# Routed tokens of an expert layer: row blocks in DRAM by indirect DMA in place of one-hot gather and combine matmuls

## The chip, the core and the metric

The kernel runs on one core of one Trainium2 chip, on its five engines: TensorE (PE in the profile; PEld is its weight load), VectorE (DVE), ScalarE (ACT), GpSimd (POOL) and SyncE (SP, which here only issues DMAs). Sixteen DMA engines move data between DRAM and SBUF. The metric is device time in microseconds, the median of the runs.

## The reference

One launch computes a two-layer encoder trunk over 256 tokens of 1024 columns in float32: per layer a token mixer, a cross-attention over 256 memory tokens, and a channel mixer, with an RMS norm ahead of each. The channel mixer of layer 0 is a dense SwiGLU; that of layer 1, the last work ahead of the final norm, sends each token to two of eight experts:

```python
def moe_swiglu(h, w_router, w_gu, w_down):
    t = h.reshape(b * s, d)
    logits = (t @ w_router).astype(jnp.float32)
    top_vals, top_idx = lax.top_k(logits, TOP_K)          # TOP_K = 2
    top_w = jax.nn.softmax(top_vals, axis=-1)
    gates = jnp.sum(jax.nn.one_hot(top_idx, N_EXPERTS, dtype=jnp.float32) * top_w[..., None], axis=1)
    out = jnp.zeros_like(t)
    for e in range(N_EXPERTS):                            # N_EXPERTS = 8
        out = out + gates[:, e:e + 1] * swiglu(t, w_gu[e], w_down[e])
    return out.reshape(b, s, d)
```

An expert's w_gu is 1024 x 7168 (gate and up halves), its w_down 3584 x 1024: 44 MB an expert, 352 MB in all.

## The kernel before

Products that must keep float32's precision are made of three passes over the fast float32r format: each operand is split in a high part (ScalarE copies it, `split_hi`, L339) and the rest (VectorE subtracts, `split_lo`, L344), and TensorE adds high x high, low x high and high x low. Weights arrive as pieces of 1 MB (128 x 2048 floats) in a ring of seven `raw` buffers; SP issues the load of a piece when the piece seven before it has been subtracted (`load`, `load_expert`, L373), and three pairs `w_hi`/`w_lo` hold split pieces until TensorE has used them (semaphore `used`).

Tokens lie on partitions in two tiles of 128 (`NT = 2`). For layer 1's experts, the router's logits give each token its two experts and gates, and a matmul with a triangle of ones gives each token its rank among an expert's tokens. Each expert has 128 slots; a second pass over all experts would follow if one had over 128 tokens, and here there is one pass.

The loop runs over the experts (`it`), and each engine has its own copy of it with an order written out by hand. TensorE's is, in seven chunks c of 512 hidden columns: `gate_up(c, 0)` and `gate_up(c, 1)`, two pieces each of twelve 128x512 matmuls (L1557 to L1559); `turn(c)`, four transposes of the product of silu(gate) and up (L1568); `down(c)`, two pieces of twelve matmuls (L1582 to L1584). A piece is used in TensorE's order: gate 0, up 0, gate 1, up 1, down 0, and so on, 42 in all.

Around it stand the steps that bring tokens to slots and back:
- `gather(r)` (L1518), between the last turn and the last down: 32 matmuls of `tok_hi`/`tok_lo` with the one-hot matrix `pick` make the next expert's tokens, transposed, in two banks; ScalarE (`gather_hi`, L738) and VectorE (`gather_lo`, L1164) split them into `xe_hi`, `xe_lo`.
- `pick` and `gpick` (gates in it) are made by VectorE; two transposes of `gpick` (L1602) give `place` (slot to token) and `gslot` (a slot's gate).
- The expert's result in banks 4 and 5 is scaled by `gslot` and split (`y_hi` on ScalarE, L778; `y_lo` on VectorE, L1244); `combine` (L1530), eight matmuls with `place` in the next round, puts it back in token order, and VectorE adds it to `res` (`add_combined`, L1174). A last combine and four adds follow the loop, then the final norm (L829) and the stores of the output.

The loop's order on ScalarE at an expert's end: split of the last pieces, `a_hi` of the last turn, `gather_hi`, splits of the next expert's first two pieces, eviction of y, split of the third. On VectorE: `a_lo` (L1197), `gather_lo`, and the same splits.

POOL issues loads of gains and small tensors (`load_gain`, L398) and makes the pooling windows (L443 to L452); after the gain load of the last norm it has no work.

## Time and profile before

| | us |
|---|---|
| median of 3 runs (lowest to highest) | 1658.89 (1657.49 to 1660.53) |
| the profiled execution, its span | 1657.5 |
| TensorE busy | 1575.0 (95%) |
| VectorE busy | 1301.0 (78%) |
| ScalarE busy | 1011.4 (61%) |
| POOL busy | 36.8 (2%) |

The profiled execution is one run of the program; its span reaches from the first to the last instruction. In the profile a line number is that of the printed kernel, and of a helper where a helper records the operation, as L344 for every `w_lo`. A timeline row with x4 merges four neighbours, and its duration is from the first's start to the last's end. A matmul's duration is its latency, longer than the step to the next matmul's start. The dense layer 0 and layer 1's mixer and attention fill the time up to some 635 us, the routing stands at 636 to 652 us, and the expert loop fills the rest but the last 16 us.

### The profile page before, as it was taken

To read this page: it belongs to the slowest core of one execution; us is meant where nothing else is said; L and a number is where in the kernel's file an instruction comes from. 1 tells how busy PE (TensorE), PEld (TensorE's weight loads), DVE (VectorE), ACT (ScalarE), POOL (GpSimd) and SP (SyncE) were. 2 spreads that over 40 slices of the span, in tenths; PEclk is the share of its full clock that TensorE was granted. 3 is DMA by queue.
4 is the path that set the end of the run, shared out by engine and by line. 5 is a ranking of instruction groups with operands and counts; after the bars stand their busy time and mean duration, and the time that the engine had idled before them with its cause. 6 is when DMAs were issued, how large, how long until landed. Compare 5 with 4: busy or idle time off the path is not lost.

```text
span 1657.5 us, 21942 instructions
## 1 busy us (share of the span) xinstructions
PE 1575.0 (95%) x8297; PEld 1355.9 (82%) x8297; DVE 1301.0 (78%) x1128; ACT 1011.4 (61%) x857; POOL 36.8 (2%) x54
## 2 busy tenths in 40 slices
PE   6897889999898887999999999999999999999997
PEld 6896769999897776888888888888888888888885
DVE  5987554445669556988988988988988988988987
ACT  5344443443454534777777677777777777777775
POOL 3200000000020000000000000000000000000000
PEclk9998999999999898999999999999999999999998
DMA  9653434565443332999999999999999999999993
GB/s 349 205 166 118 136 112 155 179 201 180 153 153 102 116 101 94 352 378 335 361 366 342 348 383 342 358 370 341 348 378 340 354 375 342 352 377 335 357 377 140
DMA packets 204304, 450.37 MB, mean 272 GB/s; under 512 B 7297, under 2 KB 32050, under 8 KB 204256
## 3 DMA queue, kind: packets, MB, share of 16 engines
q1 hardware_dynamic: 202416, 444.62, 75.4%
q0 software_dynamic: 1552, 3.96, 0.7%
q10 hardware_dynamic: 288, 1.12, 0.2%
q8 instruction: 34, 0.56, 0.1%
q14 instruction: 14, 0.11, 0.0%
HBM read 448.62 MB, written 1.05 MB: 271 GB/s over the span
## 4 chain that ended last, share of the span: by engine, by line
PE 91%; DVE 5%; ACT 2%; issue 1%; DMA 1%; SPq 0%; DVEq 0%; ACTq 0%
PE bank L1557 12%; PE bank L1559 12%; PE bank L1558 12%; PE bank L1582 6%; PE bank L1583 6%; PE bank L1584 6%; PE bank L1287 6%; PE bank L1288 6%; PE bank L1289 6%; PE bank L1568 1%; DVE z L909 1%; PE bank L1299 1%; PE bank L1301 1%; PE bank L1300 1%; DVE w_lo L344 1%; PE bank L1484 1%
## 5 line engine op out<-in xcount | busy, mean ns | idle before, releaser
L344 DVE TENSOR_TENSOR w_lo<-raw,w_hi 128x2048 fp32r<-128x2048 f32 (+1 forms) x422 | 961.4, 2287 | 253.4 <-ACT w_hi L339 252.4
L339 ACT ACTIVATE w_hi<-raw 128x2048 fp32r<-128x2048 f32 (+1 forms) x422 | 806.4, 1914 | 312.6 <-PE bank L1559 122.6
L1557 PE MATMUL bank<-w_hi,xe_hi 128*128 128x512 f32 x896 | 355.3, 396 | 0.1
L1559 PE MATMUL bank<-w_hi,xe_lo 128*128 128x512 f32 x896 | 350.2, 391 | 0.0
L1558 PE MATMUL bank<-w_lo,xe_hi 128*128 128x512 f32 x896 | 349.7, 390 | 0.0
L1287 PE MATMUL bank<-act_hi,w_hi 128*128 128x256 f32 x816 | 235.9, 289 | 8.0 <-issue 4.2
L1288 PE MATMUL bank<-act_lo,w_hi 128*128 128x256 f32 x816 | 234.4, 287 | 0.0
L1289 PE MATMUL bank<-act_hi,w_lo 128*128 128x256 f32 x816 | 234.2, 287 | 0.0
L1559 PEld LDWEIGHTS bank<-w_hi,xe_lo 128*128 128x128 f32 x896 | 168.6, 188 | 36.0
L1557 PEld LDWEIGHTS bank<-w_hi,xe_hi 128*128 128x128 f32 x896 | 168.7, 188 | 35.2 <-DVE w_lo L344 2.0
L1558 PEld LDWEIGHTS bank<-w_lo,xe_hi 128*128 128x128 f32 x896 | 168.7, 188 | 33.6
L1582 PE MATMUL bank<-w_hi,a_hi 128*128 128x512 f32 x448 | 174.9, 391 | 0.0
L1583 PE MATMUL bank<-w_lo,a_hi 128*128 128x512 f32 x448 | 174.5, 390 | 0.0
L1584 PE MATMUL bank<-w_hi,a_lo 128*128 128x512 f32 x448 | 174.4, 389 | 0.0
L1287 PEld LDWEIGHTS bank<-act_hi,w_hi 128*128 128x128 f32 x816 | 160.4, 197 | 9.8 <-DVE act_lo L839 4.6
L1288 PEld LDWEIGHTS bank<-act_lo,w_hi 128*128 128x128 f32 x816 | 160.3, 196 | 0.4
L1289 PEld LDWEIGHTS bank<-act_hi,w_lo 128*128 128x128 f32 x816 | 160.1, 196 | 0.0
L1584 PEld LDWEIGHTS bank<-w_hi,a_lo 128*128 128x128 f32 x448 | 84.1, 188 | 17.5
L1582 PEld LDWEIGHTS bank<-w_hi,a_hi 128*128 128x128 f32 x448 | 84.2, 188 | 17.3
L1583 PEld LDWEIGHTS bank<-w_lo,a_hi 128*128 128x128 f32 x448 | 84.2, 188 | 17.1
L909 DVE SCALAR_TENSOR_TENSOR z<-hpad,par,z 128x256 f32<-128x256 f32 x138 | 66.7, 548 | 0.4
L755 ACT ACTIVATE sil<-bank 128x512 f32<-128x512 f32 x56 | 33.5, 599 | 43.3 <-PE bank L1559 43.3
(248 smaller groups left out, 1409.2 us busy)
## 6 DMA issues: line engine op xcount, KB each, us to landing
raw<-in_w_gu_moe_dram SPq DMA_DIRECT2D x227, 1024.0 KB, 7.0
raw<-in_w_down_moe_dram SPq DMA_DIRECT2D x112, 1024.0 KB, 6.7
raw<-in_w_gu_dense_dram SPq DMA_DIRECT2D x22, 1024.0 KB, 5.1
raw<-in_w_in_dram SPq DMA_DIRECT2D x16, 1024.0 KB, 8.5
raw<-in_w_down_dense_dram SPq DMA_DIRECT2D x11, 1024.0 KB, 5.0
raw<-in_w_mem_kv_dram SPq DMA_DIRECT2D x8, 1024.0 KB, 5.8
raw<-in_w_out_dram SPq DMA_DIRECT2D x8, 1024.0 KB, 4.9
raw<-in_w_q_dram SPq DMA_DIRECT2D x8, 1024.0 KB, 5.1
```

Of the source, the lines that this page charges most:

```text
L339: nc.scalar.activation(w_hi[q % SPLIT][:, 0:n], raw[q % RAW][:, 0:n], ACT.Copy).then_inc(hi_done, 1)
L344: nc.vector.tensor_tensor(w_lo[q % SPLIT][:, 0:n], raw[q % RAW][:, 0:n], w_hi[q % SPLIT][:, 0:n].bitcast(F32), ALU.subtract).then_inc(lo_d ...
L909: ins = nc.vector.scalar_tensor_tensor(out=acc, in0=src, scalar=w, in1=acc, op0=ALU.mult, op1=ALU.add)
L1287: mm(dst, hi[:, k, cols], act_hi[:, k0 + k, :], start=begin, stop=False, skip_group_check=True)
L1288: mm(dst, hi[:, k, cols], act_lo[:, k0 + k, :], start=False, stop=False, skip_group_check=True)
L1289: ins = mm(dst, lo[:, k, cols], act_hi[:, k0 + k, :], start=False, stop=end, skip_group_check=True)
L1557: mm(dst, xe_hi[:, kk, :], hi[:, k, :], start=kk == 0, stop=False)
L1558: mm(dst, xe_hi[:, kk, :], lo[:, k, :], start=False, stop=False)
L1559: ins = mm(dst, xe_lo[:, kk, :], hi[:, k, :], start=False, stop=kk == KD - 1)
L1582: mm(bank[4 + o][:, :], ah, hi[:, k, w], start=begin, stop=False)
L1583: mm(bank[4 + o][:, :], ah, lo[:, k, w], start=False, stop=False)
L1584: ins = mm(bank[4 + o][:, :], al, hi[:, k, w], start=False, stop=end)
```

## The change

The one-hot matrices and what is made with them go: `tok_hi`/`tok_lo`, `pick`, `gpick`, `place`, `gslot`, gather's and combine's matmuls, `y_hi`/`y_lo`, and the adds. In their place stand two tensors in DRAM, `x_sorted` with 17 blocks of 128 rows and `y_sorted` with 16. VectorE works out for each token and each of its two choices j a row, 128 times the expert plus the rank (plus 7 x 128 more for a rank of 128 or over). POOL scatters the token rows by four indirect DMAs (two tiles, two choices) to `x_sorted` ahead of the loop, and after it fetches them by four more from `y_sorted` into `back`, which VectorE adds to `res` with the gates, four fused multiply-adds of 1024 columns. In the loop SP loads the next expert's block into `x_rows` behind piece 16, `gather` transposes it with eight transposes, and ScalarE copies the result to `y_rows` and issues its store, ahead of the third split of the next expert. All of `x_sorted` and half of `y_sorted` are filled with zeros by 25 DMAs on POOL behind the gain load of layer 1's first norm. `BLOCKS = 2 * E + 1` and `X_AT = 16` are new constants; the new tiles and semaphores are left out of the diff below, as are small edits (a removed iota constant, `norm`'s wait for one `added`, the removed `tok_hi` copy on ScalarE).

```diff
--- before.py
+++ after.py
@@ -356,11 +357,18 @@
                     sp.dma_start(v[:, :, :], mem[0].rearrange("(t p) d -> p t d", p=P)).then_inc(s_mem, 16)
                 load(sp, q, src, q - RAW + 1 if q >= RAW else None)
-            def expert_round(pass_pieces, e):
+            def load_rows(it):
+                sp.wait_ge(gathered, it * 2 + 2)
+                sp.dma_start(x_rows[:, :], x_sorted[bass.ds((it + 1) * SLOTS, SLOTS), :]).then_inc(x_in, 16)
+            def expert_round(pass_pieces, e, it):
                 for i in range(AHEAD_E, NE_PIECE):
                     load_expert(e, i, pass_pieces)
+                    if i == X_AT:
+                        load_rows(it)
                 nxt = (e + 1) % E
                 for i in range(AHEAD_E):
                     load_expert(nxt, NE_PIECE + i, pass_pieces)
@@ -455,9 +464,26 @@
                     load_gain(2)
                     load_gain(3)
                     load_gain(4)
+                    pool.wait_ge(zeros_set, 1)
+                    for r in range(BLOCKS + E):
+                        at, rows_of = (r, x_sorted) if r < BLOCKS else (r - BLOCKS + E, y_sorted)
+                        pool.dma_start(rows_of[at * SLOTS:(at + 1) * SLOTS, :].rearrange("p (a d) -> p a d", d=P),
+                                       zeros[:, :].rearrange("p (a d) -> p a d", a=1).broadcast_to([P, D // P, P])
+                                       ).then_inc(sorted_zeroed, 16)
                 else:
                     load_gain(6)
                     load_gain(7)
+            pool.wait_ge(sorted_zeroed, 16 * (BLOCKS + E))
+            pool.wait_ge(rows_known, 1)
+            for t in range(NT):
+                for j in range(2):
+                    pool.indirect_dma_start(x_sorted[:, :], bass.IndirectOffsetOnAxis(row[:, j, t, :], 0),
+                                            xn[:, t, :], None).then_inc(x_scattered, 16)
+            pool.wait_ge(y_all, 1)
+            for t in range(NT):
+                for j in range(2):
+                    pool.indirect_dma_start(back[:, j, t, :], None, y_sorted[:, :],
+                                            bass.IndirectOffsetOnAxis(row[:, j, t, :], 0)).then_inc(y_back[t], 16)
         @block.scalar
@@ -738,6 +763,9 @@
                     nc.scalar.activation(xe_hi[:, 4 * b:4 * b + 4, :], pair[1][b][:, :].rearrange("p (k s) -> p k s", k=4),
                                          ACT.Copy).then_inc(xe_hi_done, 1)
+            nc.scalar.activation(small[:, 39:40], eps_col, ACT.Copy).then_inc(y_stored, 16)
+            act.wait_ge(x_scattered, 16 * 2 * NT)
+            act.dma_start(x_rows[:, :], x_sorted[0:SLOTS, :]).then_inc(x_in, 16)
             gather_hi(0)
             act.wait_ge(routed, 1)
             n_pass = act.value_load(passes[0:1, 0:1], min_val=1, max_val=2)
@@ -774,11 +802,16 @@
                     gather_hi(it + 1)
                     hi(NE_PIECE, NE_PIECE + AHEAD_E - 1)
                     act.wait_ge(used, before + (MOE0 + NE_PIECE))
+                    act.wait_ge(y_stored, it * 16 + 16)
                     for b in range(2):
-                        nc.scalar.activation(y_hi[:, b * 512:(b + 1) * 512], bank[4 + b][:, :], ACT.Copy,
-                                             scale=gslot[:, 0:1]).then_inc(y_hi_done, 1)
+                        nc.scalar.activation(y_rows[:, b * 512:(b + 1) * 512], bank[4 + b][:, :],
+                                             ACT.Copy).then_inc(y_out, 1)
+                    act.wait_ge(y_out, it * 2 + 4)
+                    act.dma_start(y_sorted[bass.ds(it * SLOTS, SLOTS), :], y_rows[:, :]).then_inc(y_stored, 16)
                     hi(NE_PIECE + AHEAD_E - 1, NE_PIECE + AHEAD_E)
-            norm(7, last_adds=n_pass * (4 * E))
+            act.wait_ge(y_stored, n_pass * (16 * E) + 16)
+            nc.scalar.activation(small[:, 38:39], eps_col, ACT.Copy).then_inc(y_all, 1)
+            norm(7, last_adds=True)
         @block.vector
@@ -1119,44 +1152,27 @@
             dve.wait_ge(chain, last)
             nc.vector.tensor_tensor(mask[:, :, :], hot[:, 0, :, :], hot[:, 1, :, :], ALU.add).then_inc(masks, 1)
-            dve.wait_ge(tok_split, 1)
-            nc.vector.tensor_tensor(tok_lo[:, :, :], xn[:, :, :], tok_hi[:, :, :].bitcast(F32),
-                                    ALU.subtract).then_inc(tok_split, 1)
+            first_row = done(nc.vector.tensor_scalar(row0[:, :, :], idx[:, :, 0:2].rearrange("p t j -> p j t"),
+                                                     float(SLOTS), None, ALU.mult))
             dve.wait_ge(ranks, 1)
-            link(nc.vector.scalar_tensor_tensor(out=slot1[:, :, :],
-                                                in0=bank[6][:, 0:NT * E].rearrange("p (t e) -> p t e", t=NT),
-                                                scalar=1.0, in1=mask[:, :, :], op0=ALU.add, op1=ALU.mult))
...
+            in_order = bank[6][:, 0:NT * E].rearrange("p (j t e) -> p j t e", j=1, t=NT).broadcast_to([P, 2, NT, E])
+            link(nc.vector.tensor_tensor(hot_rank[:, :, :, :], in_order, hot[:, :, :, :], ALU.mult))
+            link(nc.vector.tensor_reduce(rank[:, :, :], hot_rank[:, :, :, :], AX.X, ALU.add))
+            dve.wait_ge(chain, first_row)
+            done(nc.vector.tensor_tensor(row0[:, :, :], row0[:, :, :], rank[:, :, :], ALU.add))
+            link(nc.vector.tensor_scalar(later[:, :, :], rank[:, :, :], float(SLOTS), float((E - 1) * SLOTS), ALU.is_ge,
+                                         ALU.mult))
+            nc.vector.tensor_tensor(row[:, :, :, 0], row0[:, :, :], later[:, :, :], ALU.add).then_inc(rows_known, 1)
             link(nc.vector.tensor_reduce(cnt[:, 0:1], bank[6][:, NT * E:(NT + 1) * E], AX.X, ALU.max))
             link(nc.vector.tensor_scalar(cnt[:, 1:2], cnt[:, 0:1], float(SLOTS), 1.0, ALU.is_gt, ALU.add))
             nc.vector.tensor_copy(passes[:, :], cnt[:, 1:2]).then_inc(routed, 1)
...
             dve.wait_ge(r_exp, 1)
             link(nc.vector.tensor_scalar(gw[:, 1, :, :], ex[:, :, :], 1.0, None, ALU.add))
             link(nc.vector.reciprocal(gw[:, 0, :, :], gw[:, 1, :, :]))
             link(nc.vector.tensor_tensor(gw[:, 1, :, :], ex[:, :, :], gw[:, 0, :, :], ALU.mult))
...
+            for b in range(2):
+                nc.vector.tensor_copy(y_rows[:, b:b + 1], eps_col).then_inc(y_out, 1)
             def gather_lo(r):
                 for b in range(2):
@@ -1197,35 +1206,13 @@
                         nc.vector.tensor_tensor(a_lo[c % 2][:, :], bank[6 + c % 2][:, :], a_hi[c % 2][:, :].bitcast(F32),
                                                 ALU.subtract).then_inc(m_alo, 1)
-                    def own_wait(k):
-                        dve.wait_ge(loop_chain, it * own + k)
-                    lo(AHEAD_E, 4)
-                    add_combined(it, 0)
-                    lo(4, 6)
-                    add_combined(it, 1)
+                    lo(AHEAD_E, 6)
                     product(0)
-                    nc.vector.tensor_copy(gcol[:, :, :], gate[:, :, bass.ds(it, 1)]).then_inc(loop_chain, 1)
-                    nc.vector.tensor_copy(rcol[:, :, :], rank[:, :, bass.ds(it + 1, 1)]).then_inc(loop_chain, 1)
...
                     lo(6, 8)
                     a_split(0)
                     lo(8, 10)
                     product(1)
                     lo(10, 12)
-                    dve.wait_ge(placed_t, it + 1)
-                    nc.vector.tensor_reduce(gslot[:, :], bank[7][:, 0:S], AX.X, ALU.add)
-                    nc.vector.tensor_scalar(place[:, :], bank[7][:, 0:S], 0.0, None, ALU.is_gt).then_inc(placed, 1)
                     for c in range(2, CE):
                         b = 6 * c - 2
                         lo(b + 2, b + 4)
@@ -1237,19 +1224,17 @@
                     lo(6 * CE - 2, 6 * CE)
                     a_split(CE - 1)
                     gather_lo(it + 1)
-                    lo(NE_PIECE, NE_PIECE + AHEAD_E - 1)
...
-                    lo(NE_PIECE + AHEAD_E - 1, NE_PIECE + AHEAD_E)
-            rounds = n_pass * E
-            add_combined(rounds, 0)
-            add_combined(rounds, 1, pair[0])
+                    lo(NE_PIECE, NE_PIECE + AHEAD_E)
+            for t in range(NT):
+                dve.wait_ge(y_back[t], 16 * 2)
+                for j in range(2):
+                    ins = nc.vector.scalar_tensor_tensor(out=res[:, t, :], in0=back[:, j, t, :], scalar=gw[:, j, t, :],
+                                                         in1=res[:, t, :], op0=ALU.mult, op1=ALU.add)
+                    if j == 0:
+                        link(ins)
+                ins.then_inc(added, 1)
+            dve.wait_ge(added, NT)
             for c in range(2):
-                dve.wait_ge(added, rounds * 4 + (3 + c))
                 last = square(res, c)
             dve.wait_ge(chain, last)
             norm(7)
@@ -1517,25 +1502,13 @@
             def gather(r):
-                pe.wait_ge(picked, r + 1)
+                pe.wait_ge(x_in, r * 16 + 16)
                 for k in range(KD):
-                    dst = pair[1][k // 4][:, (k % 4) * SLOTS:(k % 4 + 1) * SLOTS]
-                    for t in range(NT):
-                        cols = slice(k * P, (k + 1) * P)
-                        mm(dst, tok_hi[:, t, cols], pick[:, t, :], start=t == 0, stop=False)
-                        ins = mm(dst, tok_lo[:, t, cols], pick[:, t, :], start=False, stop=t == NT - 1)
+                    ins = nc.tensor.transpose(pair[1][k // 4][:, (k % 4) * SLOTS:(k % 4 + 1) * SLOTS],
+                                              x_rows[:, k * P:(k + 1) * P], ident)
                     if k % 4 == 3:
                         ins.then_inc(gathered, 1)
-            def combine(r, t, banks=bank[6:8]):
-                cols = slice(t * P, (t + 1) * P)
-                for b in range(2):
-                    w = slice(b * 512, (b + 1) * 512)
-                    mm(banks[b][:, :], place[:, cols], y_hi[:, w], start=True, stop=False)
-                    mm(banks[b][:, :], place[:, cols], y_lo[:, w], start=False, stop=True).then_inc(combined, 1)
-            pe.wait_ge(tok_split, 2)
             gather(0)
             pe.wait_ge(routed, 1)
             n_pass = pe.value_load(passes[0:1, 0:1], min_val=1, max_val=2)
@@ -1585,38 +1558,21 @@
                             ins.then_inc(used, 1)
                     gate_up(0, 0)
-                    pe.wait_ge(y_lo_done, it * 2 + 2)
-                    pe.wait_ge(placed, it + 1)
-                    combine(it, 0)
                     gate_up(0, 1)
-                    pe.wait_ge(added, it * 4 + 2)
-                    combine(it, 1)
                     gate_up(1, 0)
-                    pe.wait_ge(added, it * 4 + 4)
                     turn(0)
                     gate_up(1, 1)
+                    pe.wait_ge(y_out, it * 2 + 2)
                     down(0)
-                    pe.wait_ge(gpicked, it + 1)
-                    for t in range(NT):
-                        ins = nc.tensor.transpose(bank[7][:, t * P:(t + 1) * P], gpick[:, t, :], ident)
-                    ins.then_inc(placed_t, 1)
                     for c in range(2, CE):
                         pe.wait_ge(m_prod, it * CE + (c - 1))
                         gate_up(c, 0)
-                        if c == 2:
-                            pe.wait_ge(placed, it + 2)
                         turn(c - 1)
                         gate_up(c, 1)
                         down(c - 1)
                     turn(CE - 1)
                     gather(it + 1)
                     down(CE - 1)
-            rounds = n_pass * E
-            pe.wait_ge(y_lo_done, rounds * 2 + 2)
-            pe.wait_ge(placed, rounds + 1)
-            combine(rounds, 0)
-            combine(rounds, 1, pair[0])
```

## Rows read from the trace of the kernel before

**Rows 1.** The page: busy shares of the engines; GB/s in 40 slices of 41.4 us.
```profile
PE 1575.0 (95%) x8297; PEld 1355.9 (82%) x8297; DVE 1301.0 (78%) x1128; ACT 1011.4 (61%) x857; POOL 36.8 (2%) x54
GB/s 349 205 166 118 136 112 155 179 201 180 153 153 102 116 101 94 352 378 335 361 366 342 348 383 342 358 370 341 348 378 340 354 375 342 352 377 335 357 377 140
```
**Rows 2.** The page: the chain that ended last, by engine.
```profile
PE 91%; DVE 5%; ACT 2%; issue 1%; DMA 1%; SPq 0%; DVEq 0%; ACTq 0%
```
**Rows 3.** Waits, 700 to 1600 us: who for whom, us in total, times, longest.
```profile
PEld bank L1557 <- DVE w_lo L344: 1.8, 7, 0.3
```
**Rows 4.** Timeline ahead of the first expert: start us, us, engine, line, operation, [idle].
```profile
642.75 0.37 PE L1516 MATMUL bank<-mask,cst 128*128 128x8 f32 x2
643.90 0.17 DVE L1128 SCALAR_TENSOR_TENSOR slot<-bank,mask 128x16 f32<-128x16 f32 x1
...
645.24 0.45 PE L1525 MATMUL bank<-pick,tok_hi 128*128 128x128 f32 x1 [2.12 <-DVE pick L1137]
...
652.10 0.73 PE L1557 MATMUL bank<-w_hi,xe_hi 128*128 128x512 f32 x1
...
654.75 0.39 PE L1557 MATMUL bank<-w_hi,xe_hi 128*128 128x512 f32 x1
```
**Rows 5.** Windows: stretch, its length, TensorE busy us, granted clock, DMA share, GB/s.
```profile
650.00:655.00 5.00, 5.00 (x19) 0.53 0.00 0
```
**Rows 6.** Timeline at the end: TensorE's last down matmul, VectorE's last adds.
```profile
1641.54 0.39 PE L1584 MATMUL bank<-w_hi,a_lo 128*128 128x512 f32 x1
...
1647.27 2.48 DVE L1174 TENSOR_TENSOR res<-bank,res 128x512 f32<-128x512 f32 x4
```
**Rows 7.** Timeline from the first expert's last down matmul to the second's combine.
```profile
777.18 1.27 ACT L778 ACTIVATE y_hi<-bank,gslot 128x512 fp32r<-128x512 f32 x2 [0.80 <-PE bank L1584]
778.34 3.72 ACT L339 ACTIVATE w_hi<-raw 128x2048 fp32r<-128x2048 f32 x2
...
780.28 4.49 DVE L344 TENSOR_TENSOR w_lo<-raw,w_hi 128x2048 fp32r<-128x2048 f32 x2 [0.26 <-ACT w_hi L339]
...
782.42 0.39 PE L1535 MATMUL bank<-y_hi,place 128*128 128x512 f32 x1
...
783.10 0.39 PE L1536 MATMUL bank<-y_lo,place 128*128 128x512 f32 x1
```
**Rows 8.** Timeline at the first expert's last turn, the gather behind it, and a_split.
```profile
767.48 0.60 PE L1568 MATMUL bank<-cst,prod 128*128 128x128 f32 x4
767.83 0.30 PE L1525 MATMUL bank<-pick,tok_hi 128*128 128x128 f32 x1
...
768.11 0.60 ACT L763 ACTIVATE a_hi<-bank 128x512 fp32r<-128x512 f32 x1 [1.24 <-PE bank L1568]
...
769.11 0.68 DVE L1197 TENSOR_TENSOR a_lo<-bank,a_hi 128x512 fp32r<-128x512 f32 x1
...
771.44 0.44 PE L1582 MATMUL bank<-w_hi,a_hi 128*128 128x512 f32 x1
```
**Rows 9.** Timeline: issues of DMAs on POOL and on ScalarE's queue.
```profile
18.71 0.98 POOL L424 DMA_DIRECT2D wr<-in_w_router_dram  x1
...
444.83 0.53 POOL L398 DMA_DIRECT2D gain<-in_xattn_norm_g_dram  x1 [198.22 <-DVE xn L829]
...
0.74 0.42 ACTq L465 DMA_DIRECT2D cst<-in_table_dram  x1
```
**Rows 10.** DMA issues: tensors, queue, count, KB each, median us to landing.
```profile
raw<-in_w_gu_moe_dram SPq DMA_DIRECT2D x227, 1024.0 KB, 7.0
...
gain<-in_ffn_norm_g_dram POOLq DMA_DIRECT2D x2, 512.0 KB, 4.2
...
out_dram<-xn SPq DMA_DIRECT2D x2, 512.0 KB, 2.7
```
**Rows 11.** Windows: one expert, 60 us of it; per engine busy us, clock, DMA, GB/s.
```profile
891.40:1014.93 123.53, 123.52 (x577) 102.65 (x576) 110.17 (x73) 89.71 (x60) 0.00 (x0) 1.00 0.98 358
950.00:1010.00 60.00, 60.00 (x274) 49.68 (x273) 52.78 (x29) 44.88 (x30) 0.00 (x0) 1.00 1.02 380
```

95 lines of the change are left out of this document (26 added, 69 removed).

## Prediction

> **What bounds the kernel now.** I read the page's busy shares and slices first, then the chain that ended last, then the waits, and last the timelines at the three places that the change touches. TensorE is busy 95% of the span and carries 91% of the chain [rows 1, 2]; the DMA slices stand at 335 to 383 GB/s from 660 us to the end, so the weight stream runs close behind it [rows 1]. From 700 to 1600 us TensorE's weight loads waited for a split weight 1.8 us in all [rows 3], and no wait is put to a DMA. The expert loop runs from 652.10 to 1641.93 us (the last matmul's 1641.54 + 0.39) [rows 4, 6], 989.8 us; less the 1.2 us that its first six matmuls lose at the granted clock of 0.5, the lower of the two levels [rows 5], (988.6)/8 = 123.6 us an expert. A 128x512 matmul takes 0.227 us from start to start (three steps in 782.42 to 783.10) [rows 7]; 504 of them are 114.3 us, so 9.3 us an expert is other TensorE work: gather, combine, place and seven turns. That is what the change cuts, and two new stretches of waiting, ahead of the loop and behind it, are what it adds.
>
> **In the loop, removed from TensorE.** The 32 gather matmuls take 767.83 to 771.44 = 3.61 us [rows 8]. The eight combine matmuls take 8 x 0.227 = 1.81 us. The two place transposes cost what transposes cost in the turn row: four in 0.60 us, the last one 0.27 long, so 0.11 us each, 0.22 us [rows 8]. Sum 5.64 us an expert.
>
> **In the loop, added to TensorE.** Eight transposes of x_rows, 8 x 0.11 = 0.88 us. They end at 767.83 + 0.88 = 768.71, but the down projection behind them needs a_lo, which VectorE starts at 769.11 and ends at 769.79 [rows 8]; that work does not get earlier, as a_hi waits for the turn and a_lo for the last weight split of the expert. The old gather hid it. So TensorE waits until about 769.85 and the gather's place shrinks from 3.61 to 2.02 us: 1.59 us saved, not 2.73. Without this stall it would be 1.1 us more. Net 1.59 + 1.81 + 0.22 = 3.62 us.
>
> A second stall comes at the next expert's third piece. After the last down matmul ScalarE evicts y in two steps (1.16 us from 777.18 to 778.34) and only then converts that piece (1.9 us), and VectorE subtracts it (2.29 of the 4.49 us pair, done 782.57), 0.75 us ahead of the matmuls that begin behind combine at 783.33 [rows 7]. The change takes the 0.91 us of combine out and puts ScalarE's wait for its own eviction and its DMA issue in between; an issue on ScalarE's queue took 0.42 us [rows 9]. 0.75 - 0.91 - 0.42 = -0.58: about 0.6 us of waiting at each of seven boundaries. Range 0.2 (the issue costs nothing) to 1 us. Loop: 8 x 3.62 - 7 x 0.6 = 24.8 us saved.
>
> At no price: VectorE's adds, picks, gslot, place and y_lo (it is off the path, and its splits only get earlier); x_rows' load, issued on SP after piece 16, half an expert before its use (SP's next weight loads are queued behind its wait for the last gather, long over); down(0)'s wait for y_out, long over. If x_rows' cover were gone it would cost one 512 KB landing, 3 to 4 us an expert.
>
> **The weight stream behind it.** A load is issued when the piece seven before has been subtracted; seven pieces of twelve matmuls are 7 x 2.72 = 19.1 us, less 1.9 and 2.3 for the splits leaves 15 us, and a 1 MB gate/up load lands after 7.0 us [rows 10]: 8 us to spare. The new period, 123.6 - 3.1 = 120.5 us, must move 42 MB of weights and two 512 KB row blocks, 45.09e6 B: 374 GB/s. The trace shows 358 over one whole expert and 380 over 60 us within one [rows 11]. So 380 is reached with no wait, and I take the stream as hidden; the bounds are 358 and something above 380. That stretch is one of a core that runs alone [rows 11]. The Trainium skill's page DMA: Bandwidth & Descriptors (Where 436 GB/s comes from) puts the limit of HBM transfers at about 358 GB/s a core, and by that rule the loop could not shrink at all; the row speaks against it here, and I carry it as the rival below.
>
> **Ahead of the loop.** Now: ranks' last matmul ends at 643.12, the old chain of small VectorE steps goes from 643.90 to the gather at 645.24, the gather runs at a granted clock of 0.5, and the first expert matmul starts at 652.10 [rows 4, 5]. With tok_lo gone the new chain starts at 643.15 and takes about as long per step, 1.1 us for five: rows known at 644.2. POOL then issues four indirect DMAs. The trace has no indirect one; the nearest issue rows are 0.53 us (128 descriptors) and 0.98 us (1024 small ones) [rows 9]. I take 1.0, nearer to the second since an index is read for each row; bounds 0.53 and 2.0 (twice the dearest row). Four scatters are 2.1 MB, 5.5 us at 380 GB/s, and a 512 KB DMA lands 2.7 to 4.2 us after its issue [rows 10]; the last is issued at 647.2 to 648.2 and lands by about 651.6. Then ScalarE's load of x_rows, 0.1 + 3.8 us: 655.5. Four transposes at the lower clock (0.2 us each, as the gather's of now), xe_hi and xe_lo (0.6 and 0.7, as a_hi and a_lo) put the first expert matmul at 657.9, 5.8 us later. TensorE sits idle for 12 us before it, so more matmuls run at the lower clock than the six of now: from 652.10 to 654.75 [rows 4] they lost 1.2 us, and twice that is 1.3 us more. Sum 7.1 us; ends 3.5 us (0.53 and 2.7 throughout) and 16 us (2.0 each and 6 us a landing).
>
> **Behind the loop.** Now: last matmul ends 1641.93, y_hi, y_lo, eight combines and four adds (2.48 us together) end at 1649.75, and the span ends 7.8 us later at 1657.5 [rows 6]. Changed: eviction to 1643.2, store issue 0.42 and landing 2.7 (as the output rows') to 1645.9, ScalarE's signal 0.2, POOL's first gather at 1646.2. Four gathers are 2.1 MB again: the first lands after 4.0, each further one 1.4 us later, so 1650.2, 1651.6, 1653.0, 1654.4. Token tile 0's two fused adds of 1024 columns (2 x 1.25 by the four 512-wide adds) end at 1654.2, tile 1's at 1656.9, and 7.8 us of norm and output follow: 1664.7. Sum 7.2 us; ends 4 and 15 us, by the same bounds.
>
> **The zero fill.** 25 DMAs on POOL, 13 MB in 512 B pieces, behind the gain load whose issue ended at 246.6 us. POOL's next work is the load at 444.83, before which it idled 198 us; 25 x 0.98 = 25 us of issue fits [rows 9]. In those slices the stream moves 112 to 201 GB/s of the 380 that it can [rows 1]. Price 0; if the cover failed, 13.1e6 B / 380e3 = 34 us at most.
>
> **Sum.** 1657.5 - 24.8 + 7.1 + 7.2 = 1647.0 us for the profiled execution. It lies 1.4 us under the median of the runs, so 1648.4 us.
>
> **Rivals.**
> *The weight stream becomes the bound (slower).* For: the boundary, where TensorE now uses no weights for 5.6 us an expert, is where the stream catches up. Against: 380 GB/s for 60 us without a wait. Its price: at rate r the loop takes 8 x 45.09e3/r. The 14.3 us at the ends are eaten up when the period is 121.8 us, r = 370; below 369 it is slower. At 358, as an expert moves now, 126.0 us: 1657.5 + 8 x 2.4 + 14.3 + 1.4 = 1692. At 368 (between), 1664. By the page's 358 it would be this 1692.
> *Indirect DMAs are dear.* 2 us an issue and late landings, 16 + 15 us at the ends: 1657.5 - 24.8 + 31 + 1.4 = 1665. For: no row shows one. Against: 1024 descriptors cost 0.98 us.
> *No stall takes the gather's place.* If a_lo and the third piece come earlier than I read, the loop saves 8 x 4.76 = 38 us: 1635. Against: a_lo's 769.11 depends on nothing that the change moves.
> *The zero fill is not hidden,* up to 34 us, when the dense stage's stream has no spare: 1660 to 1680. Its slices say otherwise.
> That the change does not do what it says is not one: with one pass, as now, each expert's block is read whole.
>
> **Chances.** Forecast 0.55 (1642 to 1656), no stall 0.10, dear indirect DMAs 0.17 (a fifth of it still faster, the rest about half the same, half slower), stream-bound 0.13 (part of it between 1656 and 1662), zero fill 0.05. A measurement here tells about 0.2%, 3.3 us, from no change. So faster 0.68, same 0.15, slower 0.17. The range 1636 to 1665 leaves out the far end of the stream rival and of the zero fill and the lowest of the no-stall case, some 2 in 10.
>
> **What would show it.** In the changed profile: a wait of TensorE's down matmuls on a_lo of 1.1 us at each expert's end, one on w_lo of about 0.6 us at the third piece, and a period near 120.5 us; the first expert matmul near 658; about 22.8 us from the last matmul to the end. If TensorE, ScalarE or VectorE wait for a raw load or x_rows in the loop, the stream rival holds; if dense-stage matmuls move, the zero fill does. I am wrong if the indirect DMAs take POOL more than 2 us each or land later than 8 us, or if TensorE stalls at the boundary for more than 4 us.

## The result, and the profile after

The changed kernel takes 1654.9 us (median), the kernel before 1658.8 us in the same comparison: a ratio of 0.9973, interval 0.9964 to 0.9982. It is faster, by 3.9 us where 10.5 were forecast. The profiled execution has a span of 1651.6 us, 5.9 us under that of before; 2.2 us of this are its start: VectorE copies the logits at 637.43 us where the profile before has 639.62, ahead of everything that the change touches but the zero fill. In the fourteen profiles of this study that copy comes at 635.97 to 640.22 us, in no order by kernel. So I count from it, and by the parts of the forecast's sum:

| part | forecast | measured |
|---|---|---|
| loop, the half clock at its start left out | -24.8 | -23.4 |
| ahead of the loop, its half clock included | +7.1 | +8.4 |
| behind the loop, last matmul to the end | +7.2 | +11.2 |
| sum | -10.5 | -3.8 |

The loop went from 989.8 to 968.0 us (first expert matmul 656.70, the last one ends at 1624.72). The busy shares and slices of the page after (a bracket such as [rows 1] names the rows of the kernel before to set beside them):

```profile
PE 1530.1 (93%) x7993; PEld 1311.3 (79%) x7993; DVE 1255.1 (76%) x1005; ACT 1007.3 (61%) x858; POOL 68.2 (4%) x88
GB/s 348 207 179 118 124 119 332 318 200 179 153 154 102 117 100 153 307 368 373 374 389 351 377 390 347 390 377 359 380 384 352 394 374 352 393 371 360 390 372 114
```
TensorE lost 45 us of work; the span lost only 6. The two slices of 332 and 318 GB/s are the zero fill. In the loop the slices now reach 394 GB/s. The waits of TensorE from 650 to 1660 us (who for whom; us in total, times, longest) [rows 3]:

```profile
PE bank L1507 <- DMA x_rows<-x_sorted: 13.2, 1, 13.2
PE bank L1555 <- DVE a_lo L1206: 7.8, 8, 1.0
PE bank L1530 <- DVE w_lo L345: 4.8, 7, 0.7
PE bank L1530 <- DVE xe_lo L1180: 0.6, 1, 0.6
```
The first row is the new stretch ahead of the loop; the second and third are the two stalls that the forecast named, on a_lo at each expert's end (0.97 us) and at the third piece of the next (0.69 us). Both can be seen in the timeline from the first expert's last turn to the second's third piece [rows 7, 8]:

```profile
771.80 1.04 PE L1507 MATMUL bank<-cst,x_rows 128*128 128x128 f32 x8
...
773.01 0.68 DVE L1206 TENSOR_TENSOR a_lo<-bank,a_hi 128x512 fp32r<-128x512 f32 x1
...
773.82 0.49 PE L1555 MATMUL bank<-w_hi,a_hi 128*128 128x512 f32 x1 [0.98 <-DVE a_lo L1206]
...
779.68 1.09 ACT L807 ACTIVATE y_rows<-bank 128x512 f32<-128x512 f32 x2 [0.88 <-PE bank L1557]
780.95 0.38 ACTq L810 DMA_DIRECT2D y_sorted<-y_rows  x1
...
781.43 3.72 ACT L340 ACTIVATE w_hi<-raw 128x2048 fp32r<-128x2048 f32 x2 [0.66 <-ACT y_rows L807]
...
785.73 0.50 PE L1530 MATMUL bank<-w_hi,xe_hi 128*128 128x512 f32 x1 [0.72 <-DVE w_lo L345]
```
Between its eviction and the split of the third piece ScalarE stands 0.66 us: 0.18 us until the store's issue begins, 0.38 us of issue, 0.10 us to the split. TensorE then waits 0.72 us at that piece. Ahead of the loop [rows 4], the timeline, and the windows there (stretch, length, busy time of TensorE, its weight load, VectorE, ScalarE and GpSimd, then granted clock, DMA share and GB/s) [rows 5]:

```profile
641.69 0.16 DVE L1165 TENSOR_TENSOR row<-row,later 128x4 uint32<-128x4 f32 x1
...
642.74 1.05 POOL L480 DMA_INDIRECT x_sorted<-xn,row  x1 [10.67 <-DVE row L1165]
644.09 1.00 POOL L480 DMA_INDIRECT x_sorted<-xn,row  x1 [0.30 <-issue]
...
646.66 0.96 POOL L480 DMA_INDIRECT x_sorted<-xn,row  x1 [0.30 <-issue]
650.69 0.33 ACTq L768 DMA_DIRECT2D x_rows<-x_sorted  x1
654.08 1.97 PE L1507 MATMUL bank<-cst,x_rows 128*128 128x128 f32 x8 [13.15 <-DMA x_rows<-x_sorted]
...
656.70 0.79 PE L1530 MATMUL bank<-w_hi,xe_hi 128*128 128x512 f32 x1 [0.65 <-DVE xe_lo L1180]
```
```profile
655.00:660.00 5.00, 4.35 (x13) 3.28 (x13) 1.38 (x2) 1.19 (x2) 0.00 (x0) 0.50 0.00 2
660.00:665.00 5.00, 5.00 (x18) 3.96 (x17) 0.83 (x1) 1.92 (x1) 0.00 (x0) 0.72 0.00 0
```
An indirect DMA keeps GpSimd for 0.96 to 1.05 us and the next begins 0.30 us later. From the logits' copy to the first expert matmul it is 19.3 us where it was 12.5, and the first 14 matmul steps (from one matmul's start to the next) take mostly 0.427 us, at the lower clock (1.2 GHz), in place of 0.227: 2.9 us lost where the kernel before lost 1.3 in six. The table moves these 1.6 us from the loop to the part ahead of it. Behind the loop [rows 6]:

```profile
1624.33 0.39 PE L1557 MATMUL bank<-w_hi,a_lo 128*128 128x512 f32 x1
1624.84 1.09 ACT L807 ACTIVATE y_rows<-bank 128x512 f32<-128x512 f32 x2 [0.88 <-PE bank L1557]
1626.09 0.34 ACTq L810 DMA_DIRECT2D y_sorted<-y_rows  x1
1626.53 1.91 ACT L340 ACTIVATE w_hi<-raw 128x2048 fp32r<-128x2048 f32 x1 [0.61 <-ACT y_rows L807]
1628.47 2.29 DVE L345 TENSOR_TENSOR w_lo<-raw,w_hi 128x2048 fp32r<-128x2048 f32 x1 [2.19 <-ACT w_hi L340]
1628.74 0.20 ACT L813 ACTIVATE small<-small 128x1 f32<-128x1 f32 x1 [0.30 <-DMA y_sorted<-y_rows]
...
1629.21 2.42 POOL L485 DMA_INDIRECT back<-y_sorted,row  x1 [981.59 <-ACT small L813]
...
1631.94 0.96 POOL L485 DMA_INDIRECT back<-y_sorted,row  x1 [0.30 <-issue]
...
1634.45 0.94 POOL L485 DMA_INDIRECT back<-y_sorted,row  x1 [0.30 <-issue]
1637.47 5.21 DVE L1231 SCALAR_TENSOR_TENSOR res<-back,gw,res 128x1024 f32<-128x1024 f32 x4 [6.70 <-DMA back<-y_sorted,row]
```
The store and GpSimd's start come as forecast, but the first gather takes 2.42 us, two and a half times what the others take, and the adds end 18.0 us behind the last matmul where 15.0 were forecast.

Theory 1 was at this point: the loop saves what the forecast said, and the ends cost 19.6 us in place of 14.3. The rivals: the weight stream holds the loop (theory 2), the zero fill costs the dense stage time (theory 3).

### The profile page after: what moved, and what is told of

The parts are those of the page before. It is cut to its first block, busy times and chain, and to the rows that moved or that the text cites. A ratio compares the mean times of both kernels' runs of the same rounds, so it can differ in the third digit from the quotient of the medians.

```text
span 1651.6 us, 21235 instructions
## 1 busy us (share of the span) xinstructions
PE 1530.1 (93%) x7993; PEld 1311.3 (79%) x7993; DVE 1255.1 (76%) x1005; ACT 1007.3 (61%) x858; POOL 68.2 (4%) x88
## 4 chain that ended last, share of the span: by engine, by line
issue 60%; PE 31%; DVE 5%; ACT 1%; DMA 1%; POOL 0%; POOLq 0%; SPq 0%; DVEq 0%; ACTq 0%
PE bank L1272 6%; PE bank L1273 6%; PE bank L1274 5%; DVE z L942 1%; PE bank L1284 1%; PE bank L1286 1%; PE bank L1285 1%; DVE w_lo L345 1%; PE bank L1469 1%; PE bank L1468 1%; PE bank L1253 1%; PE bank L1470 1%; PE bank L1367 1%; PE bank L1432 1%; PE bank L1446 1%
## 5 line engine op out<-in xcount | busy, mean ns | idle before, releaser
L1273 PE MATMUL bank<-act_lo,w_hi 128*128 128x256 f32 x816 | 233.4, 286 | 0.0
L1272 PEld LDWEIGHTS bank<-act_hi,w_hi 128*128 128x128 f32 x816 | 159.2, 195 | 10.1 <-DVE act_lo L872 4.8
```

Of the source, the lines that this page charges most:

```text
L1272: mm(dst, hi[:, k, cols], act_hi[:, k0 + k, :], start=begin, stop=False, skip_group_check=True)
L1273: mm(dst, hi[:, k, cols], act_lo[:, k0 + k, :], start=False, stop=False, skip_group_check=True)
```

## The experiments

**The two stalls, one at a time.** First, the third split ahead of the store, `store_late`:

```diff
+                    hi(NE_PIECE + AHEAD_E - 1, NE_PIECE + AHEAD_E)
                     act.wait_ge(y_out, it * 2 + 4)
                     act.dma_start(y_sorted[bass.ds(it * SLOTS, SLOTS), :], y_rows[:, :]).then_inc(y_stored, 16)
-                    hi(NE_PIECE + AHEAD_E - 1, NE_PIECE + AHEAD_E)
```


> The changed kernel with one swap: at the end of each expert ScalarE does the third split of the next expert before it issues the store of y (in the changed kernel it waits for its own two evictions and issues the store first). Theory 1 (what is left of the wait at the third piece, 0.69 us a time and 4.8 us over the loop, is the store in front of the split): the wait at the third piece falls to 0 to 0.2 us, the loop gets 3.5 to 4.5 us shorter, and since the last store is issued about 1.9 us later the end gets that much longer: about 1652.3 us, 2.5 less than the changed kernel's 1654.9. Rival (the third split waits for the evictions or for the load and not for the store): the wait stays at 0.6 to 0.7 us, and the end still gets 1.9 us longer: 1656.8.

1647.2 us, ratio to the kernel before 0.9937 (0.9923 to 0.9950). The wait on w_lo is gone from TensorE's list, the rest stands:

```profile
PE bank L1507 <- DMA x_rows<-x_sorted: 13.0, 1, 13.0
PE bank L1555 <- DVE a_lo L1206: 7.9, 8, 1.0
PE bank L1530 <- DVE xe_lo L1180: 0.6, 1, 0.6
```
The loop takes 962.9 us, 5.1 less. The expected price at the end did not come; there the timeline of this run shows why:

```profile
1619.06 1.91 ACT L340 ACTIVATE w_hi<-raw 128x2048 fp32r<-128x2048 f32 x1
1619.34 0.34 ACTq L811 DMA_DIRECT2D y_sorted<-y_rows  x1
```
The store's issue does not wait for the split ahead of it on ScalarE; it goes out while the split runs. In the changed kernel the split stood behind both the wait for y_out and the store's issue, and this run moves it ahead of both: which of the two costs how much it doesn't separate. The end even became 1.0 us shorter (25.8 us), as VectorE's last w_lo comes earlier, which matters below. The median fell by 7.7 us, the loop and the end together by 6.1; in the profiles 1.5 us of the rest is the earlier start.

Second, the last turn earlier, `turn_early`:

```diff
                         gate_up(c, 1)
-                        down(c - 1)
+                        if c < CE - 1:
+                            down(c - 1)
+                    down(CE - 2, (0,))
                     turn(CE - 1)
+                    down(CE - 2, (1,))
...
-                    lo(6 * CE - 2, 6 * CE)
+                    lo(6 * CE - 2, 6 * CE - 1)
                     a_split(CE - 1)
+                    lo(6 * CE - 1, 6 * CE)
```


> The changed kernel with the transposes of the last a block moved up: TensorE does the turn of the seventh chunk between the two halves of the sixth chunk's down product, and VectorE does its a_split one piece earlier, so that it is done long before the last down product asks for a_lo. Theory 1 (the loop is bound by TensorE, and the 0.97 us wait on a_lo is a wait of its own): the wait is gone, 7.8 us over the loop, about 1647.1 us against 1654.9. Theory 2 (the loop is bound by the stream of the weights, and the wait on a_lo only stands where the time would be lost anyway): the wait shows up elsewhere in the expert, at a piece whose load or split is late, and the time falls by less than 3 us: 1652 to 1655.

1643.8 us, ratio 0.9915 (0.9901 to 0.9930). The wait on a_lo is gone, none took its place, and the loop is 9.8 us shorter (958.2). That is 1.22 us an expert where the list of waits showed 0.97. From the first of gather's transposes to the first matmul with a_hi it is 0.79 us here, where the changed kernel takes 2.02; the eight transposes' rows last 1.03 us, as a row lasts longer than the step to the next, and the list counts a wait only from the end of the row ahead. The two stalls were time of their own, which speaks for theory 1.

**Is the stream near?** `dose` adds 1 MB of traffic to each expert, `best_dose` the same to the kernel without stalls (below):

```diff
                     if i == X_AT:
                         load_rows(it)
+                        sp.dma_start(dump[bass.ds(it * P, P), :], w_gu_moe[0, 0, 0:P, 0:2048]).then_inc(dumped, 16)
```


> The changed kernel with 1 MB more DMA traffic in each expert: behind the load of x_rows SP also issues a copy of 128 rows of 2048 numbers of the weights to a place in DRAM that nobody reads; it is read and written in DRAM and doesn't go through SBUF. It is twice the bytes of the x and y rows of an expert (0.5 MB each way). Theory 1 (TensorE bounds the loop and the loads have slack): the loop gets 0 to 3 us longer, 1655 to 1658. Theory 2 (the stream of the weights, with the rows in it, bounds the loop): 1 MB at the 380 to 394 GB/s of the loop's slices is 2.7 us for each expert, 21 us over the eight: 1676.

1655.2 us, ratio 0.9981 (0.9971 to 0.9991), as the changed kernel; the loop takes 968.05 us where it took 968.02. Loads of gate and up pieces land after a median of 8.7 us in place of 7.4 (from issue to landing, all 227), and TensorE's waits in the loop are the same two. Theory 2 falls for this kernel.

> The kernel of the three edits together, with the 1 MB of extra traffic in each expert that cost the changed kernel nothing (a copy from DRAM to DRAM on SP's queue behind the load of x_rows). There is no wait left in its loop, 119.2 us an expert. Theory 1 (TensorE bounds this loop too): 1637.7, within 2 us. Theory 2 (without the waits the weight stream stands right behind): 43.5 MB an expert (42 MB of weights, 1 MB of rows, 1 MB extra and what the copy reads) at the 397 GB/s that the fastest slices of the run with the extra traffic showed is 113 us, still under 119, so that only a place where the stream falls behind for some us could show: 1640 or more, with waits on a load's landing.

1637.5 us against 1637.7, and the loop 953.0 us against 953.2; from 800 to 1500 us the mean is 389 GB/s. There is slack even with no stall left. (An expert's bytes are more than the expectation's 43.5 MB: 42 pieces, two row blocks and the copy, counted once, are 46.1e6 B, which at its 397 GB/s take 116 us, not 113; still under 119.)

**The long first gather.** `warm` lets GpSimd do one gather early:

```diff
+            pool.wait_ge(x_scattered, 16 * 2 * NT)
+            pool.indirect_dma_start(back[:, 0, 0, :], None, x_sorted[:, :],
+                                    bass.IndirectOffsetOnAxis(row[:, 0, 0, :], 0)).then_inc(warmed, 16)
+            pool.wait_ge(warmed, 16)
             pool.wait_ge(y_all, 1)
```


> The changed kernel with one more indirect DMA: after its four scatters GpSimd gathers 128 rows of x_sorted into back and waits for them, while the experts run; the same place is overwritten by the real gather at the end. Theory 1a (the first gather at the end takes 2.42 us in place of 0.96 because it is the first of its form that GpSimd issues, for instance code that is loaded): the first gather at the end takes about 0.96 us, the end gets 1.4 us shorter, 1653.4 against 1654.9. Theory 1b (it is long because GpSimd has stood waiting for 980 us, or because of what it waits for): it stays at 2.42 us and the time at 1654.9. The rows of the extra gather are not used.

1654.6 us, ratio 0.9974 (0.9964 to 0.9984), and the end as long as the changed kernel's (26.8 us). The early gather took 0.99 us though it was the first of its form, and the first one at the end 1.87 us: neither guess. In this run VectorE's last w_lo and that gather are

```profile
1631.21 2.29 DVE L345 TENSOR_TENSOR w_lo<-raw,w_hi 128x2048 fp32r<-128x2048 f32 x1 [2.20 <-ACT w_hi L340]
```
```profile
1632.46 1.87 POOL L489 DMA_INDIRECT back<-y_sorted,row  x1 [977.75 <-ACT small L817]
```
The gather ends 0.83 us behind the end of w_lo. In the changed kernel it is 1631.63 against 1630.76, 0.87 us, and in `store_late`, where the gather takes 1.70 us, 0.87 again. So the length seems to follow VectorE. `lo_next` takes that w_lo, a split that nobody uses behind the last expert, out of the way:

```diff
-            lo_upto(MOE0 + AHEAD_E - 1)
+            lo_upto(MOE0 + AHEAD_E - 2)
...
-                    lo(AHEAD_E, 6)
+                    lo(AHEAD_E - 1, 6)
...
-                    lo(NE_PIECE, NE_PIECE + AHEAD_E)
+                    lo(NE_PIECE, NE_PIECE + AHEAD_E - 1)
```


> The changed kernel with VectorE's third w_lo of the next expert moved over the loop's edge, from the end of an expert to the start of the next, so that behind the last expert no such split runs. In all five traces of the changed kernel and its four variants the first gather's issue on GpSimd ends 0.83 to 0.87 us behind the end of this w_lo, whenever it began (it takes 1.70 to 2.42 us). Theory 1c (GpSimd's issue of an indirect DMA stands still while VectorE's long subtraction runs): the first gather takes 0.94 to 1.05 us, the second one is issued some 1.4 us earlier, and the end gets 1.4 us shorter: 1653.4 against 1654.9. Rival (the first gather is long for another reason that happens to end there): it stays at 1.7 to 2.4 us, time unchanged. Either way the waits at the third piece stay at 0.6 to 0.9 us.

1652.1 us, ratio 0.9961 (0.9948 to 0.9975). GpSimd's first two rows at the end:

```profile
1630.57 0.99 POOL L485 DMA_INDIRECT back<-y_sorted,row  x1 [981.65 <-ACT small L813]
1631.86 0.96 POOL L485 DMA_INDIRECT back<-y_sorted,row  x1 [0.30 <-issue]
```
The end takes 24.6 us in place of 26.85, of which the earlier gathers are 1.3 us and the landing of the last output rows 1.0 (below). So the issue of an indirect DMA stands while VectorE's subtraction runs. The Trainium skill's page SBUF — State Buffer (Who interferes with whom) says that a VectorE instruction with two inputs in SBUF contends with a GpSimd instruction that reads SBUF, and that such a contention is an exclusive lock. The traces agree, as w_lo has two such inputs and the indirect DMA is given its rows from SBUF: the gather's issue ends 0.83 to 0.87 us behind w_lo's end, about what an issue takes alone. The same section of the Trainium skill infers that such an instruction does not hold up GpSimd's making of DMA descriptors. For this indirect DMA the runs say otherwise, and the measurement decides: 2.42 us beside w_lo, 0.99 without it.

**Half of the change at a time.** `x_only` and `y_only` are the kernel before with one half:

```diff
# x_only: rows by scatter, combine and place as before
-                pe.wait_ge(picked, r + 1)
+                pe.wait_ge(x_in, r * 16 + 16)
...
+                    ins = nc.tensor.transpose(pair[1][k // 4][:, (k % 4) * SLOTS:(k % 4 + 1) * SLOTS],
+                                              x_rows[:, k * P:(k + 1) * P], ident)
# y_only: rows of y through DRAM, the gather by pick as before
-                    pe.wait_ge(y_lo_done, it * 2 + 2)
-                    pe.wait_ge(placed, it + 1)
-                    combine(it, 0)
```


> The kernel before with the x half of the change alone: rows scattered to x_sorted by four indirect DMAs, loaded as x_rows and transposed eight times; combine, place, gpick and the split of y stay as in the kernel before (the zero fill covers x_sorted only, with descriptors half as long). Theory 1 (gains and prices add up place by place): the loop saves the 1.59 us that were forecast for the gather's place, 8 x 1.59 = 12.7 us, and the start of the loop comes 8.3 us later as in the changed kernel, so 4.4 us less than the kernel before: 1654.2. The wait on a_lo stands there with 0.97 us a time, the wait at the third piece does not (combine covers it, and no store is issued). Theory 2 (the weight stream bounds the loop): the loop saves less than 6 us, and the time is 1660 or more.

1655.0 us, ratio 0.9979 (0.9970 to 0.9988). The loop starts 19.25 us behind the logits, its end is that of the kernel before (15.62 us), and the loop takes 979.7 us, 10.1 less than 989.8: 11.8 without the half clock (2.9 us lost), where 12.7 were expected. In the loop only the wait on a_lo stands there.

> The kernel before with the y half of the change alone: y goes to y_sorted as whole rows, and four indirect DMAs fetch the two rows of each token behind the loop; the gather stays a product with the one-hot pick (back lies in the place of tok_hi and tok_lo, and the zero fill covers y_sorted only, with descriptors half as long). Theory 1: eight combines and two place transposes an expert go, 8 x 2.03 = 16.2 us; seven waits at the third piece come, 4.8 us; the end gets 11.3 us longer, as in the changed kernel: 0.1 us less than the kernel before, 1658.4. No wait on a_lo. Theory 2: the loop saves less than 6 us, 1664 or more.

1660.2 us, ratio 1.0009 (1.0000 to 1.0018). The loop takes 979.15 us, 10.7 less (11.4 expected), with the wait on w_lo alone (4.8 us, seven times); the end is 10.3 us longer, and the start 0.9. So the y half does not pay as it stands, and what the change gains is the x half's. Loop gains of 10.1 and 10.7 add up to 20.8, the changed kernel's loop is 21.8 shorter. The missing 1.0 us is the half clock, which all three have at the loop's start (`y_only` loses 2.5 us in 12 steps): without it the two gain 11.8 and 11.9, where the changed kernel gains 23.4. The parts are separate.

**The zero fill.** `fill2` does it twice:

```diff
+                        pool.dma_start(dump[r * SLOTS:(r + 1) * SLOTS, :].rearrange("p (a d) -> p a d", d=P),
+                                       zeros[:, :].rearrange("p (a d) -> p a d", a=1).broadcast_to([P, D // P, P])
+                                       ).then_inc(sorted_zeroed, 16)
```


> The changed kernel with the zero fill done twice: behind each of the 25 DMAs that zero a block of x_sorted or y_sorted GpSimd issues the same once more, to a place in DRAM that nobody reads (13 MB more, about 25 us more of GpSimd). Theory 1 (the fill is hidden under the dense stage): 1654.9 as the changed kernel, within 1.5 us, and the loads of the dense stage land as before. Theory 3 (the fill costs the dense stage part of its time): the price doubles; were it 3 us of the 6.5 us by which the forecast was missed, 1658.

1654.1 us, ratio 0.9974 (0.9965 to 0.9983): the changed kernel's time. The logits are copied at 637.34 us. GpSimd issues the doubled fill until 360 us, and its next work is at 442.7 us. Theory 3 falls.

**What the change allows.** `best` has `turn_early`, `store_late` and `lo_next` together.

> The changed kernel with three edits together: the last turn between the halves of the sixth down product, the third split ahead of the y store, and VectorE's third w_lo at the start of the next expert. If they add up as their own traces say (loop 9.8 and 5.1 us shorter, end 1.5 us shorter), the time is 16.4 us below the changed kernel: 1638.5, and 20 us below the kernel before. If the weight stream becomes the bound once TensorE waits no more, there are waits at pieces whose load lands late, and the time is 1642 or more.

1637.7 us, ratio 0.9876 (0.9861 to 0.9891), 17 us below the changed kernel. No wait is left in the loop (953.2 us); from 800 to 1500 us (columns as in the windows above):

```profile
800.00:1500.00 700.00, 700.00 (x3184) 577.96 (x3183) 617.03 (x342) 526.31 (x354) 0.00 (x0) 1.00 1.02 379
```
Then the start. `first_pick`, made from `best`, lets expert 0 alone use the one-hot product, with the scatter beside it:

```diff
-                pe.wait_ge(x_in, r * 16 + 16)
+                pe.wait_ge(x_in, r * 16)
...
-            gather(0)
+            pe.wait_ge(tok_split, 2)
+            pe.wait_ge(picked, 1)
+            for k in range(KD):
+                dst = pair[1][k // 4][:, (k % 4) * SLOTS:(k % 4 + 1) * SLOTS]
+                for t in range(NT):
+                    cols = slice(k * P, (k + 1) * P)
+                    mm(dst, tok_hi[:, t, cols], pick[:, t, :], start=t == 0, stop=False)
+                    ins = mm(dst, tok_lo[:, t, cols], pick[:, t, :], start=False, stop=t == NT - 1)
```


> The kernel of the three edits together (1637.65 us), in which expert 0 alone gets its tokens as in the kernel before, by the product with a one-hot pick; the scatter goes on beside it, and experts 1 to 7 load x_rows as they did. Theory 1 (the start of the loop is late because of the chain of four scatters, their landing and the load of x_rows, 19.3 us from the copy of the logits to the first expert matmul against 12.5): the first expert matmul comes 13 to 14 us behind the logits, and some 1.3 us of the half clock go with the 13 us of idle TensorE: 6 to 7 us less, 1631. Rival (the scatters, which now run beside expert 0, hold up its weights or VectorE's splits): waits at the pieces of expert 0 of 2 us or more in sum, and 1634 or more.

1636.5 us, ratio 0.9861 (0.9846 to 0.9877). The loop starts 12.24 us behind the logits, 7.0 sooner than in `best`, but takes 960.4 us, 7.1 longer, and TensorE waits for nothing in it. Both guesses miss. TensorE's rows with a_hi as weights, from 800 to 1500 us (line, count, shortest, median and longest duration in ns), of `best` and of `first_pick`:

```profile
L1556 PE MATMUL bank<-w_hi,a_hi x336: 389/389/476, 802.1 to 1491.7; 128*128 128x512 f32 x168
L1557 PE MATMUL bank<-w_lo,a_hi x336: 387/389/396, 802.3 to 1491.9; 128*128 128x512 f32 x168
```
```profile
L1582 PE MATMUL bank<-w_hi,a_hi x329: 393/398/481, 799.8 to 1490.9; 128*128 128x512 f32 x165
L1583 PE MATMUL bank<-w_lo,a_hi x329: 393/398/398, 800.0 to 1491.2; 128*128 128x512 f32 x165
```
These matmuls are 9 ns longer at the median, those with a_lo 4 ns; from start to start both take 233.4 ns in place of 227.4, and those with xe_hi and xe_lo don't change. 168 x 6 ns x 8 is 8.1 us. Among the new tiles ahead of a_hi and a_lo in SBUF were two of 8 bytes a partition. `first_pick2` moves only them behind the rest; other tiles shift with a_hi and a_lo, but those are no operands of these matmuls:

```diff
-        slot1 = sb("slot1", [P, NT, 1], scope=moe)
-        rcol = sb("rcol", [P, NT, 1], scope=moe)
...
         passes = sb("passes", [P, 1], I32, scope=moe)
+        slot1 = sb("slot1", [P, NT, 1], scope=moe)
+        rcol = sb("rcol", [P, NT, 1], scope=moe)
```


> The kernel in which expert 0 alone uses the one-hot pick, with one difference: slot1 and rcol, two tiles of 8 bytes a partition, are allocated behind the other tiles and not ahead of a_hi and a_lo. In the run with them ahead, the first expert matmul came 12.24 us behind the logits in place of 19.28, as expected, but the loop took 960.4 us in place of 953.2 with no wait in it: the matmuls that load a_hi or a_lo as weights took 233.4 ns from start to start in place of 227.4, and those with xe did not. Theory 1d (the place of a_hi and a_lo in SBUF costs those 6 ns, 168 times an expert, 8 us in all): 227.4 ns again, the loop 951 to 953.5 us, and about 1630 us. Rival (the scatters beside the loop or the one-hot start slow the loop): 233 ns and 1636.5 as there.

1629.6 us, ratio 0.9820 (0.9805 to 0.9835), the fastest. The loop takes 951.9 us, 8.5 less, and the same rows are back at 389:

```profile
L1582 PE MATMUL bank<-w_hi,a_hi x328: 389/389/476, 810.6 to 1483.5; 128*128 128x512 f32 x164
L1583 PE MATMUL bank<-w_lo,a_hi x328: 387/389/396, 810.8 to 1483.7; 128*128 128x512 f32 x164
```
This kernel is 25 us below the changed kernel and 30 below the one before: 16 of the 25 in the loop, 7 at its start and 2 at its end, by the profiles.

## Why the forecast had the sign and missed the size

The sign held: the loop's gain is larger than the price of the ends. The size fell short by 6.7 us in the sum, and the step that failed is the term **behind the loop**, mis-sized at 7.2 us where 11.2 came; with it, less, the loop and the start.

- *Behind the loop* (+4.0). Against "first lands after 4.0, each further one 1.4 us later": GpSimd began 4.5 us behind the last matmul (4.3 forecast), its first issue was held up by w_lo for 1.4 us, a price that the sum doesn't have at all, and the transfers took longer than reckoned: without the hold, in `lo_next`, the four land 4.3, 5.5, 5.6 and 5.8 us behind the starts of their issues, and the adds still end 1.7 us late. In the changed kernel the last lands 15.3 us behind the last matmul (12.5 forecast), and the adds end 3.0 us late. The last 1.1 us are the output: its two stores land after a median of 3.1 us in the window of the end, and after 2.7 us in the profile before [rows 10]. `lo_next` and `y_only` have the short landing, `store_late`, `warm` and `dose` the long one; what makes it stays open. The bounds, 4 to 15 us, did hold the 11.2.
- *Ahead of the loop* (+1.3). Issues of 1.0 us were right, the 0.30 us between them and the 0.9 us from row to the first issue weren't in the sum, and x_rows landed 0.5 us sooner than reckoned. The half clock cost 1.6 us more than before, with 1.3 forecast, but the reason given for it, TensorE's longer idle time, is not borne out, so that its size came near is luck. In `fill2` TensorE stands for 13.0 us, as in the changed kernel (13.2), and loses 1.4 us, about as the kernel before, and its loop is 1.4 us shorter for it (966.6 us); in `y_only` it stands for 3.0 us and loses 2.5. What sets the number of slow steps stays open.
- *The loop* (1.4 us less saved). The wait on a_lo was 0.97 us (1.1 forecast), that at the third piece 0.69 (0.6), and the period between the experts' last turns 120.7 us (120.5). Both stalls came where they were forecast, and the gather's place took 2.02 us, to the digit. At the third piece the forecast put 0.42 us for the issue alone, where ScalarE stood 0.66. The sizes of the stalls are those of the list of waits; `turn_early` got 1.22 us back at a place that shows 0.97, and `store_late` 0.73 at one that shows 0.69, so here a wait's row was less than what it cost.
- *The weight stream.* Hidden, as forecast; not a bound with 1 MB more an expert, nor with no stall left. The mean from 800 to 1500 us was 379 GB/s in `best`. The Trainium skill's page DMA: Bandwidth & Descriptors (Where 436 GB/s comes from) has HBM transfers bound at about 358 GB/s a core, by which the forecast's rival came to 1692 us; the 379 disagree, and the measurement decides. The same page of the Trainium skill (Measured (HBM→SBUF, 128 partitions, SWDGE, issued from GpSimd)) ties 358 to two cores that stream at once and has more for one alone. With that the trace agrees, as this program runs on one core.
- *Indirect DMAs dear* (2 us an issue): no; 0.94 to 1.05 us unless VectorE holds GpSimd up. But the forecast set more than 2 us as a sign of being wrong, and the first gather's 2.42 us is one. *Zero fill:* price 0, as forecast. *No stall takes the gather's place:* both stalls came, so not in this kernel; `best` shows what that case is worth: 953 us of loop, 14.8 less than the changed kernel's and 36.6 less than the one before, some 38 with the half clock left out, which is that rival's 38.

## What to carry to other kernels

A change that trades steady work for a chain at each end is worth its loop gain less two drained chains, and a chain of DMAs is priced link by link: issue, the gap to the next issue, landing, and what another engine does at that moment. Small waits at a loop's edge (here 0.97 and 0.69 us) count as often as the loop turns; together they were worth nearly four times what the whole change gained, and moving a few instructions took them away. After any new tile, look at the step of the matmuls: here two tiles of 8 bytes cost 8 us with no wait in the profile.

## What the runs showed of the hardware that I had not expected

- GpSimd's issue of an indirect DMA stands still while VectorE subtracts two tiles in SBUF (1.70 to 2.43 us in seven profiles, 0.99 with the subtraction moved away).
- A DMA issued on ScalarE's queue goes out while the ScalarE instruction ahead of it runs (0.28 us after the start of a split of 1.91 us).
- A matmul's step went from 227.4 to 233.4 ns with the place of its weights in SBUF, moved by two tiles of 8 bytes a partition. Which places cost this, no run here tells.
- This core, which runs alone, moved 389 GB/s over 700 us in `best_dose`, mostly in 1 MB loads; the kernel before had shown 380 over 60 us.
